# A hybrid scan and convolution layer on eight cores: the order of token preparation and of one small matmul

**Profiler page.** The page is one execution under the profiler, slowest core; times in us unless marked ns, Lnnn a source line. Parts: engine busy times, 40 slices in busy tenths (PEclk is TensorE's granted clock), DMA queues, the critical chain, the costliest instruction groups (busy, mean ns, idle before and its releaser), DMA issues.

```text
span 1036.0 us, 22717 instructions; the slowest of 8 cores (1027.2 to 1036.0 us)
## 1 busy us (share of the span) xinstructions
PE 952.1 (92%) x7136; PEld 557.4 (54%) x7136; DVE 665.3 (64%) x1186; ACT 581.6 (56%) x955; POOL 406.0 (39%) x549
## 2 busy tenths in 40 slices
PE   6798989989899999999999999999999999799996
PEld 1276767777545555555545545555555555444442
DVE  0065666768754677777777777777777777644433
ACT  1366666654455566666666666666666666422222
POOL 0233332220032345445454455455354455434342
PEclk9899999989999999999999999999999999899998
DMA  8895685410220022022032022032032024523442
GB/s 272 264 173 126 143 210 148 98 37 2 83 82 2 1 52 42 2 51 43 2 52 42 1 53 42 2 52 42 2 53 41 2 47 77 122 73 132 140 145 101
DMA packets 27875, 79.09 MB, mean 76 GB/s; under 512 B 2672, under 2 KB 2672, under 8 KB 26736
## 3 DMA queue, kind: packets, MB, share of 16 engines
q0 software_dynamic: 14800, 29.36, 17.4%
q1 hardware_dynamic: 12960, 48.29, 13.6%
HBM read 98.62 MB, written 8.39 MB: 103 GB/s over the span
## 4 chain that ended last, share of the span: by engine, by line
PE 64%; DVE 11%; issue 8%; ACT 6%; POOL 5%; DMA 3%; SPq 1%; DVEq 1%; ACTq 0%; POOLq 0%
PE pb L617 33%; PE pb L775 11%; PE pb L292 4%; PE pb L274 4%; DVE s_BB L1021 4%; POOL s_xt L455 3%; DVE s_BB L1022 3%; PE pb L228 2%; DVE s_UF L936 2%; ACT s_acc L807 2%; DMA s_xt<-x_own 2%; PE pb L661 1%; ACT s_junk L308 1%; PE pb L610 1%; DMA s_W<-w_ss 1%
## 5 line engine op out<-in xcount | busy, mean ns | idle before, releaser
L617 PE MATMUL pb<-s_hT_own,s_wc 128*128 128x512 bf16 x1024 | 239.5, 382 | 1.8 <-DVE s_gate_bc L997 1.8
L617 PE MATMUL pb<-s_hT_own,s_wh 128*128 128x512 bf16 x1024 | 240.9, 379 | 0.0
L617 PEld LDWEIGHTS pb<-s_hT_own,s_wc 128*128 128x128 bf16 x1024 | 97.4, 98 | 105.9 <-issue 7.3
L617 PEld LDWEIGHTS pb<-s_hT_own,s_wh 128*128 128x128 bf16 x1024 | 96.2, 98 | 99.5
L775 PE MATMUL pb<-s_hT_own,s_ymixT 128*128 128x512 bf16 x384 | 89.1, 381 | 1.9 <-POOL s_ymixT L1149 1.2
L1192 POOL TENSOR_SCALAR s_acc<-s_u,s_convw 128x512 f32<-128x512 f32 x32 | 27.2, 850 | 161.5 <-PE pb L685 138.3
L825 ACT ACT_TABLE_LOAD x32 | 41.1, 1283 | 82.0 <-PE pb L617 82.0
L292 PE MATMUL pb<-s_wpa,s_hTp 128*128 128x128 bf16 x1024 | 69.2, 231 | 0.0
L1137 POOL TENSOR_SCALAR s_SpG<-s_UG,s_rG 128x128 bf16<-128x128 f32 x120 | 44.6, 371 | 62.6 <-DVE s_UG L950 57.6
L1124 POOL TENSOR_SCALAR s_SpF<-s_UF,s_rF 128x128 bf16<-128x128 f32 x120 | 44.7, 372 | 59.3 <-DVE s_UF L936 56.8
L866 ACT ACTIVATE s_EP<-s_BB 128x512 f32<-128x512 f32 x64 | 40.4, 631 | 48.3 <-DVE s_BB L1022 48.3
(11 more groups left out here) (160 smaller groups left out, 1954.3 us busy)
## 6 DMA issues: line engine op xcount, KB each, us to landing
s_wh<-w_hd POOLq DMA_DIRECT2D x8, 1280.0 KB, 10.0
s_W<-w_ss SPq DMA_DIRECT2D x8, 1024.0 KB, 13.3
s_xt<-x_pre SPq DMA_DIRECT2D x16, 512.0 KB, 13.3
s_xt<-x_own SPq DMA_DIRECT2D x16, 512.0 KB, 7.1
s_wc<-w_cv POOLq DMA_DIRECT2D x8, 1024.0 KB, 8.8
s_wc<-x_own SPq DMA_DIRECT2D x11, 512.0 KB, 3.6
out<-s_wc SPq DMA_DIRECT2D x11, 512.0 KB, 2.7
s_wpa<-w_pa POOLq DMA_DIRECT2D x8, 512.0 KB, 10.6
```

Source lines behind the costliest of these rows:

```text
L617: mm = e.matmul(bank[:, :], lhsT=w[:, j, :], rhs=hT_own[:, b, j, :], start=(j == 0), stop=(j == KD - 1))
```

**Starting point.**

| what | value |
|---|---|
| time, median of 3 runs (lowest to highest) | 1038.92 us (1037.02 to 1155.64) |
| the profiled execution | 1037.1 us, span 1036.0 us on its slowest core |
| TensorE matmul busy | 952.1 us, 92% |
| VectorE, ScalarE, GpSimd busy | 665.3 us, 581.6 us, 406.0 us |
| chain that ended last: TensorE, VectorE, ScalarE, GpSimd | 64%, 11%, 6%, 5% |
| HBM | 98.62 MB read, 8.39 MB written, 103 GB/s over the span |

**Task.**

```python
def reference(x, c, ctx, c_ctx, norm_w, w_ada, b_ada, w_in, ...):   # BATCH 4, SEQ 4096, D_MODEL 1024, CTX_LEN 256
    shift, scale, gate = jnp.split(jax.nn.silu(c) @ w_ada + b_ada, 3, axis=-1)          # adaLN
    shift_c, scale_c, gate_c = jnp.split(jax.nn.silu(c_ctx) @ w_ada + b_ada, 3, axis=-1)
    h = rmsnorm(x, norm_w) * (1.0 + scale[:, None]) + shift[:, None]
    hc = rmsnorm(ctx, norm_w) * (1.0 + scale_c) + shift_c
    p, pc = h @ w_in, hc @ w_in[:, :HG_COLS]
    # 8 heads of 128: gated linear recurrence in both directions, started from the context's states
    qc, vc, kcf, gcf, kcb, gcb = hgrn_prep(pc, lb_f, lb_b)
    oc, s_f, s_b = bidir_scan(qc, kcf, kcb, vc, gcf, gcb, s0, s0)
    q, v, kf, gf, kb, gb = hgrn_prep(p[..., :HG_COLS], lb_f, lb_b)
    o, _, _ = bidir_scan(q, kf, kb, v, gf, gb, s_f, s_b)
    y_hg = hgrn_out(o, p[..., 4 * HG_WIDTH:HG_COLS], hg_onorm_w)    # o * rsqrt(mean(o*o) + EPS) * w * silu(gate)
    y_cv = conv_branch(p[..., HG_COLS:], conv_w)                    # bg * conv3(cg * h) * silu(gate)
    y = jnp.concatenate([y_hg, y_cv], axis=-1) @ w_out
    return rmsnorm(x + gate[:, None] * y, final_norm_w)
```

**Modification.** Three things change. In a main slot the sum of squares is issued after the slot's last projection (`bg`) and not before it, and the ring of banks follows that order. In the preparation the tiles get twelve buffers ("homes", four of them in the space of the adaLN weights), a block's transposes start at job 2, 6, 10, ... and not at 0, 4, 8, ..., and its sums of squares and scaling are placed three and two jobs ahead of that. The eight adaLN products run one after another ahead of the first transposes, the first weight piece is loaded in quarters, VectorE alone copies the products, and job 0 waits for each piece of its input by itself.

```diff
+        homes = [xt[i][:] for i in range(NXT)] + [W[:, (4 + i) * D:(5 + i) * D] for i in range(4)]
+        set_of = {0: [0, 1, 2, 3], 1: [4, 5, 6, 7], 2: [8, 9, 10, 11], 3: [0, 1, 2, 3], 4: [4, 5, 6, 7], 5: [8, 9, 10, 11],
+                  6: [0, 1, 2, 3], 7: [4, 5], 8: [6, 7, 0, 1]}
+        home = [set_of[p][i] for p in range(NPREP) for i in range(prep_tiles[p])]
+        PREP_W = 5
+
+        nth_at = [home[:xi + 1].count(home[xi]) for xi in range(NT)]
+        last_at = [max([prep_of[y] for y in range(xi) if home[y] == home[xi]], default=-1) for xi in range(NT)]
+
+        xT_at = {p: 2 + 4 * (p - 1) if p < 8 else 28 for p in range(1, NPREP)}
+        sq_at = {}
+        for p in range(1, NPREP):
+            sq_at[p] = [xT_at[p] - 3 + i // 2 for i in range(prep_tiles[p])]
+        sq_at[7] = [xT_at[7] - 3] * 2
+        sq_at[8] = [25, 25, 27, 27]
+        rstd_at = {p: max(sq_at[p]) for p in sq_at}
...
         def xT_groups(n):
-            if n >= NJP:
-                return []
-            g, i = n // 4, n % 4
-            return [(g + 1, 2 * i), (g + 1, 2 * i + 1)]
+            out = []
+            for p in range(1, NPREP):
+                per = 4 if preps[p][0] == "ctx" else 2
+                out += [(p, j) for j in range(KD) if xT_at[p] + j // per == n]
...
-        first = [pb[6], pb[7], pb[0], pb[1], pb[3], pb[4], pb[5], pb[6]]
+        first = [pb[0], pb[6], pb[1], pb[7], pb[3], pb[4], pb[5], pb[6]]
...
                 if c >= 4:
                     e.wait_ge(S["p_ada"], c - 3)
-                e.dma_start(out=wss[c % 4], in_=wss_d[c, :, :]).then_inc(S[f"d_ss{c % 4}"], 16)
+                if c == 0:
+                    for g in range(4):
+                        e.dma_start(out=wss[0][:, g * 512:(g + 1) * 512], in_=wss_d[0, :, g * 512:(g + 1) * 512]).then_inc(S[f"d_sa{g}"], 16)
+                else:
+                    e.dma_start(out=wss[c % 4], in_=wss_d[c, :, :]).then_inc(S[f"d_ss{c % 4}"], 16)
 
             def load_xt(xi):
                 p = prep_of[xi]
                 kind, b = preps[p]
                 xd = {"pre": x_pre, "own": x_own, "ctx": x_ctx}[kind]
                 row = (4 * b + xi - tile0[p]) * 128
-                if xi >= NXT:
-                    e.wait_ge(S["p_xT"], KD * (prep_of[xi - NXT] + 1))
-                e.dma_start(out=xt[xi % NXT][:], in_=xd[row:row + 128, :]).then_inc(S[f"d_x{xi % NXT}"], 16)
+                if last_at[xi] >= 0:
+                    e.wait_ge(S["p_xT"], KD * (last_at[xi] + 1))
+                elif home[xi] >= NXT:
+                    e.wait_ge(S["p_ada"], KD)
+                e.dma_start(out=homes[home[xi]], in_=xd[row:row + 128, :]).then_inc(S[f"d_x{home[xi]}"], 16)
             load_ss(0)
             load_ss(1)
             load_ss(2)
+            load_xt(0)
             load_ss(3)
             e.dma_start(out=lbl[:].rearrange("p a b c -> p (a b c)"), in_=lbl_d[:, :]).then_inc(S["d_lbl"], 16)
             e.dma_start(out=onw[:], in_=onw_d[:, :]).then_inc(S["d_misc"], 16)
             e.dma_start(out=convw[:].rearrange("p a b -> p (a b)"), in_=convw_d[:, :]).then_inc(S["d_misc"], 16)
             e.dma_start(out=normw[:], in_=normw_d[:, :]).then_inc(S["d_misc"], 16)
             e.dma_start(out=badafm[:], in_=badafm_d[:, :]).then_inc(S["d_misc"], 16)
-            for xi in range(4):
-                load_xt(xi)
+            load_xt(1)
+            load_xt(2)
+            load_xt(3)
             for c in range(4, KD):
...
             def ada(c):
-                e.wait_ge(S[f"d_ss{c % 4}"], 16 * (c // 4 + 1))
+                if c > 0:
+                    e.wait_ge(S[f"d_ss{c % 4}"], 16 * (c // 4 + (c % 4 > 0)))
                 for g in range(4):
+                    if c == 0:
+                        e.wait_ge(S[f"d_sa{g}"], 16)
                     mm = e.matmul(pb[2 + g][0:2, :], lhsT=sc2[:, c, :], rhs=wss[c % 4][:, g * 512:(g + 1) * 512],
                                   start=(c == 0), stop=(c == KD - 1))
                 mm.then_inc(S["p_ada"], 1)
 
             def rows_to_columns():
                 for col in range(2 * KD):
-                    g = col // 4
-                    e.wait_ge(S["a_row" if g % 2 == 0 else "v_row"], g // 2 + 1)
+                    if col % 4 == 0:
+                        e.wait_ge(S["v_row"], col // 4 + 1)
                     tr = e.transpose(out=pb[2][:, 2 * col:2 * col + 2], in_=mrow[:, col * 128:(col + 1) * 128], identity=ident_f[0:2, 0:2])
                 tr.then_inc(S["p_mT"], 1)
             e.wait_ge(S["v_c"], 1)
-            for c in range(KD - 2):
+            for c in range(KD):
                 ada(c)
             e.wait_ge(S["g_xs"], 4)
             e.wait_ge(S["g_const"], 3)
             for j in range(4):
                 xT(0, j, first[j])
-            ada(KD - 2)
-            ada(KD - 1)
             rows_to_columns()
             for j in range(4, 7):
                 xT(0, j, first[j])
-            e.wait_ge(S["a_ev"], 1)
+            e.wait_ge(S["v_ev"], 1)
             xT(0, 7, first[7])
 
             for n in range(NJ):
                 h, d, hT, N, k, own = jobs[n]
                 if k == 0:
                     e.wait_ge(S[f"d_pa{h}"], 16)
-                if k < NBP and h == 0:
+                if k < NBP and h == 0 and n > 0:
                     e.wait_ge(S["a_ev"], 4 * (prep_of_pre[NBP - 1 - k] + 1))
                     e.wait_ge(S["v_ev"], 4 * (prep_of_pre[NBP - 1 - k] + 1))
                 if n == NJP:
...
                 if n >= 2:
                     e.wait_ge(S["a_sg"], n - 1)
                 for j in range(KD):
+                    if n == 0:
+                        e.wait_ge(S["a_ev" if j % 2 == 0 else "v_ev"], j // 2 + 1)
...
             rstds(0)
-            for i in range(4):
-                squares(1, i)
-            rstds(1)
-            e.wait_ge(S["p_ada"], KD)
-            for g in (0, 2):
-                e.activation(out=mrow[:, g * 512:(g + 1) * 512], in_=pb[2 + g][0:2, :], func=AF.Copy).then_inc(S["a_row"], 1)
             e.wait_ge(S["v_mod"], 2)
             for j in range(0, KD, 2):
                 evict(0, j, first[j])
+            for i in range(2):
+                squares(1, i)
             e.wait_ge(S["v_lb"], 2)
             e.wait_ge(S["g_ones"], 5)
             for n in range(NJ):
...
                 for p, j in xT_groups(n):
                     if j % 2 == 0:
                         evict(p, j, pb[6])
-                g, i = n // 4, n % 4
-                if g + 2 < NPREP:
-                    if i in (1, 2):
-                        for x in range(2 * i - 2, min(2 * i, prep_tiles[g + 2])):
-                            squares(g + 2, x)
-                    if i == 2:
-                        rstds(g + 2)
+                for p in range(1, NPREP):
+                    for x in range(prep_tiles[p]):
+                        if sq_at[p][x] == n:
+                            squares(p, x)
+                    if rstd_at[p] == n:
+                        rstds(p)
...
-            for g in (1, 3):
+            for g in range(4):
                 e.tensor_copy(out=mrow[:, g * 512:(g + 1) * 512], in_=pb[2 + g][0:2, :]).then_inc(S["v_row"], 1)
...
-            e.wait_ge(S["p_ada"], KD - 3)
+            e.wait_ge(S["p_ada"], KD - 4)
             load_pa(0)
             scale(0)
-            e.wait_ge(S["p_ada"], KD - 1)
+            e.wait_ge(S["p_ada"], KD)
             load_pa(1)
-            scale(1)
-            e.wait_ge(S["p_ada"], KD)
             load_pa(2)
-            load_pa(3)
             e.memset(ones512, 1.0).then_inc(S["g_ones"], 1)
             for i in range(2):
                 e.memset(fp[i][:, 0:1], 1.0).then_inc(S["g_ones"], 1)
...
                 h, d, hT, N, k, own = jobs[n]
                 e.wait_ge(S["v_E"], n + 1)
                 e.tensor_tensor(out=carry[:, h:h + 1], in0=Ep[n % 2][:, 0:1], in1=fp[n % 2][:, 1:2], op=ALU.mult).then_inc(S["g_cy"], 1)
-                g, i = n // 4, n % 4
-                if n + 4 < NH:
-                    load_pa(n + 4)
-                if n == 8:
+                if n + 3 < NH:
+                    load_pa(n + 3)
+                if n == xT_at[PREP_W] + 5:
+                    e.wait_ge(S["p_xT"], KD * (PREP_W + 1))
                     e.dma_start(out=W[:, 4 * D:8 * D].bitcast(BF16), in_=wzb_d[:, :], max_dma_last_dim=4096).then_inc(S["d_zb"], 16)
-                if i == 2 and g + 2 < NPREP:
-                    scale(g + 2)
+                for p in range(1, NPREP):
+                    if rstd_at[p] == n:
+                        scale(p)
...
                 kinds = [("gt", m)] * CV + [("g", n)] * P1 + [("z0", n)] * P1 + [("z1", n)] * P1 + [("q", n)] * P1 + \
-                    [("h", m)] * CV + [("v", n)] * P1 + [("cg", m)] * CV + [("one", t)] * (t >= 0) + [("bg", m)] * CV
+                    [("h", m)] * CV + [("v", n)] * P1 + [("cg", m)] * CV + [("bg", m)] * CV + [("one", t)] * (t >= 0)
...
                     proj("cg", m, wv[:, 2], bm)
+                if CV:
```

(31 more changed lines are left out.)

**After the run.** Change in run time: -1.4%.

The changed kernel takes 1023.0 us (median; 1021.1 to 1025.93) against 1038.61 us, a ratio of 0.9857 with a 95% interval of 0.9824 to 0.9891: 1.4% less. One of the runs of before, at 1155.64 us, was disturbed and is left out of the ratio, which is that of the means of the others.

What follows compares the result with a forecast made beforehand. TensorE was taken as the limit in the main stage. Minus 22 us there and about plus 2 us in the preparation made minus 20 to minus 22 us: 1017.5 us, range 1008 to 1027 us for 8 in 10.

Steps and rivals of the forecast that it cites:

- 2 us more in the preparation: Preparation stage: minus 5, minus 3, plus 6 and plus 4 us, together about plus 2 us.
- bad end: All four preparation terms fail as weights and tokens compete for DMA, and the delayed accumulator stops TensorE: about 1045 us.
- The main cause: Main stage: the last projection ahead of the ones-matmul covers TensorE's 23.4 us of stops; minus 22 us after a reserve.
- 1 us aside for new stops: Main stage: work hanging on the sum starts about a microsecond later, small slack at key copies; 1 us given back.
- Start earlier by 5 us: Preparation: adaLN steps run together fill TensorE's waits and job 0 follows its pieces; 5 us earlier.
- Second block scaled during the first jobs, a new stop near 6 us: Preparation, first jobs: the block that was ready before job 0 is now scaled during them; plus 6 us.
- Late tokens of the block after that, 3 us back: Preparation, job stream: the longest stop, 4.8 us for the second block's late tokens, shrinks by about 3 us.
- Last block's lead of one job, 4 us: End of the preparation: the last block has a lead of one job, not two; 4 us more.

**Why the prediction was right, and which of its terms were not.**

Forecast was 1017.5 us, in a range of 1008 to 1027 us, from 22 us less in the main stage and 2 us more in the preparation. It came to 1023.0 us: inside the range, faster by 1.4% and so not by the 2% that was held likelier. The forecast's own terms sum to 20 us less, 1018.9 us, and not to 1017.5 us; and its bad end of 1045 us is more than the 23 us that it lets return would give on top of that, 1040.5 us. The main stage came as forecast, and the preparation cost about 6 us in place of 2.

**The main cause, as forecast.** TensorE stopped 23.4 us in 28 slots for ScalarE's squares, right before the one matmul that sums them. With a projection of 1.8 us put between, the squares are done 0.9 us before they are needed. With that move alone, and all else as before, the kernel took 1017.03 us (ratio 0.9804, interval 0.9785 to 0.9822) against 1037.68 us, and the main projections took 584.9 us in place of 606.8 us, in that run as in the whole change (584.8 us). The gain of the change is this move, 22 us of the main stage. The forecast set 1 us aside for new stops; the only one in the waits with the move alone is 0.3 us at the key copies.

**Start earlier by 5 us: right.** The adaLN steps in one run, and job 0 following its pieces, brought job 0 from 58.4 to 52.2 us (mean of the cores; 59.9 us in the kernel with the move alone, whose preparation is the same as before). With the old job schedule behind it this start is worth having: that kernel took 1012.38 us, 4.65 us under the one with the sum moved alone.

**Second block scaled during the first jobs, a new stop near 6 us: there, but hidden; that its size came out is luck.** Jobs 0 to 3 took 26.0 us in place of 18.7, 7.3 us more for the 6 that were forecast, but the stop in the trace of the result is another: for the jobs' weights, 5.4 to 10.8 us a core, in front of the one for the scaled tokens. Two more things go into the 7.3 us: 16 transposes have left these jobs, 1.8 us less, and TensorE's granted clock over them was 0.89 of 2.4 GHz in place of 0.99. When the weights came sooner, or the tokens that compete with them were asked for later, the weights' stops fell to 4.1 us or less and a stop of 5.0 to 7.2 us for the scaling stood there; the time stayed at 1024.17 and 1023.8 us. When the second block was scaled ahead of the jobs, the weights' stops stood and the time was 1022.53 us. With both remedies job 0 itself waited 6 to 7 us, because the second block's tokens then landed later, and the time was 1024.43 us. The forecast named weights and tokens that compete for the DMA engines only as the way to a bad end; here that was the ordinary case, though it cost no more than the stop that it hid.

**Late tokens of the block after that, 3 us back: mis-sized.** The forecast took the stop for these tokens, 4.8 us, from the slowest core. Over the eight cores it was 2.6 to 6.7 us, 3.69 in the mean; after the change it is 1.2 to 2.3 us, 2.05 in the mean, so 1.6 us came back. Jobs 4 to 7 took 1.1 us less.

**Last block's lead of one job, 4 us: the step that failed.** The forecast priced only that the last block is scaled one job ahead of its transposes and not two. Jobs 24 to 28 took 36.1 us in place of 27.2, 8.9 us more, not 4. These jobs took 36.1 or 36.2 us in all five kernels with the new schedule (transposes from job 2, 6, 10, ... on, twelve buffers) and 26.8 us in the kernel that has the new start with the old schedule. The last block's transposes stop 5.73 us on a core where they stopped 2.99 us under the old schedule: the short lead itself costs 2.7 us, less than was forecast. What was left out makes the rest. The context's pieces, now four to a job where only two banks take turns, stop 1.6 us twice, 3.2 us. The 16 transposes that moved here from jobs 0 and 1 take 1.8 us (eight take 0.88 us where TensorE runs without a stop); that part is no loss, as jobs 0 and 1 are rid of it. The remaining 1.2 us or so goes with a lower granted clock over these jobs, 0.91 in place of 0.93. How these parts divide the 8.9 us was read, not tried one by one; that the new schedule causes the whole was tried.

The chain behind that stop, on one core of the kernel after, from the squares of the last tiles to the transposes:

```profile
215.57 1.05 ACT L337 ACTIVATE s_junk<-s_xt 128x1024 bf16<-128x1024 f32 x1
...
216.80 1.06 ACT L337 ACTIVATE s_junk<-s_xt 128x1024 bf16<-128x1024 f32 x1
...
217.76 0.19 ACT L337 ACTIVATION_READ_ACCUMULATOR s_junk<-s_xt 128x1 f32 x1
...
218.03 1.28 ACT L342 ACT_TABLE_LOAD   x1
219.32 0.21 ACT L342 ACTIVATE s_rstd<-s_ssq 128x4 f32<-128x4 f32 x1
...
220.00 4.39 POOL L479 TENSOR_SCALAR s_xt<-s_xt,s_rstd 128x1024 f32<-128x1024 f32 x4 [0.54 <-ACT s_rstd L344]
...
224.64 1.73 PE L254 MATMUL pb<-s_ident_f,s_xt 128*128 128x128 f32 x7 [5.73 <-POOL s_xt L479]
```

From the first of these squares to the transposes it is 9.1 us, of which 1.28 us is a table load; a job without stops takes 4.4 to 4.9 us, so a lead of one job leaves about half of the chain open. The Trainium skill, ScalarE: Activation LUTs, section "What ACT_TABLE_LOAD costs", gives about 1283 ns for the load, which the 1.28 us confirm, and a drain of 1380 ns with it, which this stretch does not show: the load starts 0.08 us after ScalarE's instruction before it ended, and the next one starts 0.01 us after the load.

Against the kernel with the sum moved alone the balance of the whole change is therefore, in means of the eight cores: job 0 7.7 us earlier, jobs 0 to 3 6.7 us longer, jobs 4 to 7 2.1 us shorter, jobs 24 to 28 9.2 us longer: about 6 us lost, and 1023.0 - 1017.0 = 6.0 us was measured. Against the profiled execution of the kernel before, the same four add up to 8.9 us: its preparation is the same code as with the sum moved alone and took 3.1 us less, so a sum of such stretches is no surer than that.

**What to carry to other kernels.**

A short wait that recurs in every slot, before a single small instruction, was worth nearly what it sums to in the waits (22 of 23.4 us): put work that is ready in front of the instruction, check what its consumers lose, and the gain can be read beforehand. In a start-up that loads, scales and multiplies at once, a wait removed can uncover only the next one behind it, here three times in a row, so look for what else would be late at that place before counting its size as a gain. When work is shifted by some jobs, look at both ends of the schedule: what no longer fits at the end pays for what was freed at the beginning.

**What the runs showed of the hardware.**

After some of its stops TensorE ran slower for some microseconds, so that these stops cost more than their length. On the slowest core after the change; the columns are the stretch and its length, the busy time (and instructions) of TensorE's matmuls, its weight loads, VectorE, ScalarE and GpSimd, the granted clock as a share of 2.4 GHz, the DMA engines' share and GB/s:

```profile
57.00:64.40 7.40, 1.68 (x30) 1.50 (x27) 2.68 (x3) 7.02 (x12) 0.93 (x2) 0.75 1.01 218
64.40:68.00 3.60, 3.52 (x14) 1.48 (x15) 0.00 (x0) 0.90 (x4) 2.50 (x3) 0.57 1.02 240
```

TensorE was busy 1.68 of 7.40 us, and in the 3.60 us that followed the granted clock was 0.57, most of it at the 1.2 GHz level: eight matmuls took 3.36 us where they take 1.89 us in later jobs, 1.5 us on top of a 5.80 us stop. The Trainium skill, Perfetto Trace Analysis, section "Matmul Optimizations", says that the matmul engine scales its power with its utilization and that matmuls should therefore run back to back in batches; this stretch agrees. Not every stop did this: on another core, in the same kernel, eight matmuls took 1.89 us right behind a stop of 3.42 us:

```profile
66.25 1.89 PE L303 MATMUL pb<-s_hTp,s_wpa 128*128 128x512 bf16 x8 [3.42 <-DMA s_wpa<-w_pa]
```

In the two stretches shown first the DMA engines were full (share 1.01 and 1.02) at 218 and 240 GB/s, while the adaLN weights and first tokens had come at 349 GB/s with a share of 1.02 (20 to 30 us on another core): a full share did not mean the same rate here. In the stretch with the slower rate job weights, written as bf16 from fp32, are loaded; whether that makes the difference wasn't tried.
